# Order of the work at the start of each feed-forward stage, and of two steps of the second mixer

## The diff under test

In the first block's feed-forward stages VectorE does `turn_h` ahead of both reads of early tiles, and makes the sums of the second whole tile ahead of the two silu products (`early`). The early tiles' banks are taken in a fixed order (2, 3, then 0, 1), the first whole tile's second and sixth products go to banks 2 and 3 exchanged, and TensorE waits for the early reads of those banks before these two products. In the second block's feed-forward stages the weights of the first whole tile are loaded third, ahead of those of the half tile, and TensorE still multiplies the half tile before it. In the second block's mixer the eight spreads are made in two fours, with the first tile of the slot between them, on TensorE and on VectorE.

```diff
@@ -130,7 +130,7 @@
     def first(self, these):
         self.count(len(self.queue))
-        self.queue.sort(key=lambda entry: entry[0] not in these)
+        self.queue.sort(key=lambda entry: these.index(entry[0]) if entry[0] in these else len(these))
     def oldest(self):
         self.count(1)
@@ -379,7 +379,7 @@
         EARLY_S = 2
         N_F = D_FF // P
-        SETS = ((4, 2, 3), (5, 6, 7))
+        SETS = ((4, 3, 2), (5, 6, 7))
         PASS = ((0,), (1, 2), (3, 4), (5, 6), (7, 8), (9, 10))
@@ -390,6 +390,8 @@
         ORDER2 = (0, 1, 21) + tuple(range(2, 21))
         EARLY2 = 3
+
+        LOADS2 = (0, 1, 3, 2) + tuple(range(4, 22))
         DOWN_P = (("P1", 0, 0), ("P6", 0, 1), ("P7", 1, 0), ("P4", 1, 1), ("P5", 2, 0), ("P3", 2, 1), ("P2", 3, 0))
         def gain(name, l, c=0):
@@ -490,7 +492,8 @@
                 self.down_s(w_down, l, PASS)
             def ffn2_s(self, w_gu, w_down, l):
-                for p, f in enumerate(ORDER2):
+                for p in LOADS2:
+                    f = ORDER2[p]
                     w = min(P, D_FF2 - f * P)
                     self.cols(w_gu, l, [(0, f * P, w), (w, f * P + D_FF2, w)],
                               ("product_done", 7) if p >= EARLY2 else ("up_done", 2 if w == P else 1))
@@ -812,7 +815,7 @@
             def ffn_s(between=None):
                 gu0 = n.value("gu_ready")
-                banks.first(SETS[0][1:])
+                banks.first((2, 3))
                 for f in range(EARLY_S):
                     view, loaded = slots.next(2)
                     view = view.rearrange("p (c n) -> p c n", n=S)
@@ -823,6 +826,13 @@
                             .then_inc(sem["up_done"], 1)
                         norm_step(2 * f + half)
                 pe.wait_ge(sem["t_ready"], n("t_ready"))
+                tiles_read = banks.released()
+
+                def first_read(i):
+
+
+                    if i in (1, 5):
+                        pe.wait_ge(sem["dve_released"], tiles_read - 2 * EARLY_S + (1 if i == 1 else 2))
                 for f in range(EARLY_S, N_F):
                     slots.next(2)
@@ -838,7 +848,7 @@
                     snap0 = n.value("snapped")
                     products(((a11, b11, ra, 0, True), (s1, t1, rc, 0, True), (s2, t2, ra, 1, False),
                               (s4, b22, rc, 2, False), (s3, t3, ra, 3, False), (a12, b21, rb, 0, True),
-                              (a22, t4, ra, 4, False)), snap0)
+                              (a22, t4, ra, 4, False)), snap0, first_read if f == EARLY_S else None)
                     n("snapped", 4)
                     sum_slots.append((slots.loaded, ("product_done", n("product_done", 7)), (slots.r, None)))
                     if between:
@@ -849,10 +859,12 @@
                 n("gu_ready", gu0 + N_F - n.value("gu_ready"))
                 chunk_order[0] = (4, 5, 0, 1, 6, 7, 2, 3)
-            def products(seven, snap0):
-
-
-                for a, b_, out_, snap, start in seven:
+            def products(seven, snap0, bank_read=None):
+
+
+                for i, (a, b_, out_, snap, start) in enumerate(seven):
+                    if bank_read:
+                        bank_read(i)
                     if snap:
                         pe.wait_ge(sem["snapped"], snap0 + snap)
                     for c in range(4):
@@ -863,6 +875,9 @@
             def ffn2_s():
                 gu0, gate0, snap0 = n.value("gu_ready"), n.value("gate_ready"), n.value("snapped")
                 for p, f in enumerate(ORDER2[:EARLY2]):
+                    if p == EARLY2 - 1:
+                        slots.next(2)
+                        first_slot = (slots.r, slots.loaded)
                     view, loaded = slots.next(2)
                     view = view.rearrange("p (c n) -> p c n", n=S)
                     pe.wait_ge(*loaded)
@@ -872,7 +887,10 @@
                         norm_step(2 * p + half)
                 pe.wait_ge(sem["t_ready"], n("t_ready"))
                 for q in range(len(ORDER2) - EARLY2):
-                    slots.next(2)
+                    if q == 0:
+                        slots.r, slots.loaded = first_slot
+                    else:
+                        slots.next(2)
                     a11, a12, a21, a22 = blocks_up(slots.r)
                     i = len(sum_slots)
                     s1, s2, s3, s4 = sums_of(i, P, 4)
@@ -1165,13 +1183,15 @@
                 down(coT, CA_H, lambda k: (sem["dve_released"], weighed + k + 1))
             def mixer2():
-                def tiles_of(slots_, kind="proj_done", releaser="dve_released"):
+                def tiles_of(slots_, kind="proj_done", releaser="dve_released", between=None):
                     for tiles in slots_:
                         view, loaded = slots.next(len(tile_parts(tiles)))
                         view = view.rearrange("p (c n) -> p c n", n=S)
                         pe.wait_ge(*loaded)
                         for j, (name, i, _) in enumerate(tiles):
                             early = name == "sc" and i < 4
+                            if j == 1 and between:
+                                between()
                             if name == "kv":
                                 h_known()
                                 banks.widen()
@@ -1245,10 +1265,13 @@
                 pe.matmul(b[:, 0:N_CMP], w2s[:, layer[0], 0:P], hid[:, 0, 0:N_CMP], start=True, stop=True)
                 pe.matmul(b[0:N_CMP, 16:16 + HD], hid[:, 1, 0:N_CMP], w2s[:, layer[0], P:P + HD],
                           start=True, stop=True).then_inc(sem["attn_done"], 1)
-                for h in range(SSD_H):
-                    b = free("attn_done")
-                    spread_row(b[:, 0:S], h, 32 * (h % 4), 32, S, True, True).then_inc(sem["attn_done"], 1)
-                tiles_of(SLOTS2C[2:3])
+                def spread_sums(heads):
+                    for h in heads:
+                        b = free("attn_done")
+                        spread_row(b[:, 0:S], h, 32 * (h % 4), 32, S, True, True).then_inc(sem["attn_done"], 1)
+
+                spread_sums(range(4))
+                tiles_of(SLOTS2C[2:3], between=lambda: spread_sums(range(4, SSD_H)))
                 pe.wait_ge(sem["dve_released"], banks.released() - 2)
                 bs = [free("attn_done") for _ in range(2)]
                 for t in range(T):
@@ -1990,12 +2013,12 @@
                     tt(guT[:, f, :], e4[:, j, :], b4[:, j, :], ALU.mult).then_inc(sem["gu_ready"], 1)
                 row_factors(make_sums)
+                turn_h()
                 early_read(0)
-                turn_h()
+                early_read(1)
+                make_sums()
                 early(0)
-                early_read(1)
                 early(1)
-                make_sums()
                 for f in range(EARLY_S, N_F):
                     j = f % 4
                     ra, rb, rc = (bank[k][:, 0:P] for k in SETS[f % 2])
@@ -2515,6 +2538,8 @@
                 v.tensor_copy(kcT[:, 0:N_CMP], b[:, 0:N_CMP])
                 v.tensor_copy(vcs[0:N_CMP, :], b[0:N_CMP, 16:16 + HD]).then_inc(sem["dve_released"], 1)
                 for h in range(SSD_H):
+                    if h == 4:
+                        tiles_of([SLOTS2C[2][0:1]])
                     v.wait_ge(sem["attn_done"], n("attn_done"))
                     b = seen("dve", "attn_done")
                     stt(mT[:, h, 0:S], b[:, 0:S], cq[:, 0, h:h + 1], K("causal_t", 0, S), ALU.subtract, ALU.add)
@@ -2522,7 +2547,7 @@
                         .then_inc(sem["dve_released"], 1)
                 v.drain().then_inc(sem["exp_in"], 1)
                 less_max(nsc[:, 1, :, :], 1, 8, S)
-                tiles_of(SLOTS2C[2:3])
+                tiles_of([SLOTS2C[2][1:2]])
                 v.drain().then_inc(sem["sigmoid_in"], 1)
                 for g in sharing(NSA_H):
                     v.wait_ge(sem["attn_done"], n("attn_done"))
```

## The program it belongs to

```python
def swiglu(h, w_gu, w_down):                        # D_FF = 2816
    g, u = jnp.split(h @ w_gu, 2, axis=-1)
    return (jax.nn.silu(g) * u) @ w_down

# first block, four times in all (ffn1 and ffn2 of two layers)
x = x + HALF_STEP * swiglu(rms_norm(x, ffn_norm[l]), w_gu[l], w_down[l])

# second block: in the mixer, decay rows of 8 heads
a_cs = jnp.cumsum(a, axis=-1)
seg = a_cs[..., :, None] - a_cs[..., None, :]
decay = jnp.exp(jnp.where(causal, seg, -jnp.inf))

# second block, twice (one for each layer); D_FF_2 = 2752 = 21.5 * 128
h = rmsnorm(x, ffn_norm_w[l])
u = causal_dwconv(h @ ffn_w_up[l], ffn_conv_w[l], ffn_conv_b[l])
gate, val = jnp.split(u, 2, axis=-1)
x = x + (jax.nn.silu(gate) * val) @ ffn_w_down[l]
```

## Where the time went without the edit

| | before |
|---|---|
| median time of 3 runs | 2249.29 us (2249.14 to 2250.76) |
| time of the profiled execution | 2250.12 us |
| its span in the profile | 2248.3 us |
| PE (TensorE) busy | 2218.9 us, 99% of the span |
| DVE (VectorE) busy | 1257.0 us, 56% |
| ACT (ScalarE) busy | 529.1 us, 24% |
| POOL (GpSimd) busy | 235.9 us, 10% |
| PE share of the chain that ended last | 85% ("issue" 7%, DVE 3%) |
| granted TensorE clock | 0.997 |
| DMA | 340.11 MB, mean 151 GB/s |

### One profiled run, no edit

How to read it: one execution, slowest core, us unless ns; L and a number is a source line. 1 busy time by engine, 2 the same in 40 slices (tenths; PEclk the granted TensorE clock), 3 DMA queues, 4 the chain that set the end, 5 groups by cost and what they waited for, 6 DMA issues and landing times.

```text
span 2248.3 us, 39681 instructions
## 1 busy us (share of the span) xinstructions
PE 2218.9 (99%) x16112; PEld 2073.2 (92%) x16112; DVE 1257.0 (56%) x2656; ACT 529.1 (24%) x1402; POOL 235.9 (10%) x405
## 2 busy tenths in 40 slices
PE   8999999999999999999999999999999999999998
PEld 7999898888999999998988889999889999888998
DVE  5775325533666566632373356665748763647764
ACT  2210213401121022102322122201415510324530
POOL 1110000000111011000000001100004420003430
PEclk9999999999999999999999999999999999999999
DMA  8656653443665656564434446556536555626652
GB/s 228 169 160 182 146 151 113 119 144 113 169 170 159 179 153 170 169 167 124 151 112 133 148 131 169 160 178 140 154 104 170 160 171 145 153 92 177 169 160 92
DMA packets 540254, 340.11 MB, mean 151 GB/s; under 512 B 45180, under 2 KB 533928, under 8 KB 540072
## 3 DMA queue, kind: packets, MB, share of 16 engines
q1 hardware_dynamic: 535760, 335.46, 52.5%
q10 hardware_dynamic: 4040, 1.07, 0.2%
q0 software_dynamic: 272, 1.05, 0.1%
HBM read 336.48 MB, written 1.05 MB: 150 GB/s over the span
## 4 chain that ended last, share of the span: by engine, by line
PE 85%; issue 7%; DVE 3%; POOLq 2%; DMA 1%; POOL 1%; DVEq 1%; SPq 0%; ACT 0%; ACTq 0%
PE bank L859 27%; PE bank L636 24%; PE bank L931 15%; PE bank L695 6%; PE bank L645 4%; PE bank L1109 1%; DVE arena L1796 1%; PE bank L1100 1%; DMA ring<-in_ffn_w_gu 1%; POOLq L1753 1%; POOL arena L1755 1%; PE bank L1200 1%; PE bank L993 1%; PE bank L772 1%; DVE work L1796 1%
## 5 line engine op out<-in xcount | busy, mean ns | idle before, releaser
L636 PE MATMUL bank<-hT,ring 128*128 128x256 f32 x2016 | 444.2, 382 | 0.1
L636 PEld LDWEIGHTS bank<-hT,ring 128*128 128x128 f32 x2016 | 383.9, 191 | 54.8 <-issue 2.6
L859 PE MATMUL bank<-work,arena 128*128 128x128 f32 x2832 | 355.8, 275 | 1.9 <-ACT topw L1536 1.6
L859 PEld LDWEIGHTS bank<-work,arena 128*128 128x128 f32 x2832 | 335.5, 192 | 2.7 <-ACT topw L1536 2.0
L1796 DVE TENSOR_TENSOR arena<-ring 128x512 f32<-128x512 f32 (+1 forms) x380 | 259.2, 722 | 109.8 <-PE bank L931 84.8
L859 PE MATMUL bank<-hT,ring 128*128 128x128 f32 x1888 | 250.4, 276 | 8.4 <-DVE work L1796 5.2
L859 PEld LDWEIGHTS bank<-hT,ring 128*128 128x128 f32 x1888 | 229.7, 192 | 11.6 <-DVE work L1796 7.6
L931 PE MATMUL bank<-gates,arena 128*128 128x128 f32 x1536 | 211.1, 275 | 0.0
L931 PEld LDWEIGHTS bank<-gates,arena 128*128 128x128 f32 x1536 | 190.8, 192 | 0.5
L1384 ACT ACTIVATE hT<-xT 128x512 f32<-128x512 f32 x48 | 29.7, 628 | 588.7 <-DVE xT L1799 565.8
L636 PE MATMUL bank<-xg,ring 128*128 128x256 f32 x672 | 153.7, 385 | 1.0 <-DMA ring<-in_ffn_w_gu 1.0
(11 more groups left out here) (300 smaller groups left out, 2756.3 us busy)
## 6 DMA issues: line engine op xcount, KB each, us to landing
ring<-in_ffn_w_gu SPq DMA_DIRECT2D x176, 512.0 KB, 5.1
ring<-in_ffn_w_down SPq DMA_DIRECT2D x112, 512.0 KB, 4.5
ring<-in_ffn_w_up SPq DMA_DIRECT2D x84, 512.0 KB, 5.2
ring<-in_w_in SPq DMA_DIRECT2D x78, 512.0 KB, 5.1
ring<-in_w_in SPq DMA_DIRECT2D x26, 1024.0 KB, 5.2
ring<-in_w_out SPq DMA_DIRECT2D x16, 1024.0 KB, 4.9
ring<-in_ffn_w_down SPq DMA_DIRECT2D x32, 256.0 KB, 3.0
ring<-in_ca_w_kv SPq DMA_DIRECT2D x8, 1024.0 KB, 5.1
```

What stands on the lines that cost most here:

```text
L636: mm = pe.matmul(b[0:width, 0:S], view[:, c, a:a + width], src[:, c, :], start=(k == 0), stop=(k == C - 1))
L859: mm = pe.matmul(out_, a[:, c, :], b_[:, c, :], start=(start and c == 0), stop=(c == 3), skip_group_check=True)
```

## A guess before measuring

TensorE, busy 99% of the span, was taken to bound the kernel; 4.1 + 3.6 + 1.8 = 9.5 us of waits, plus restarts, less about 1 us returning, gave near 9.8 us: 2239.5 us, range 2236.0 to 2244.0.

## Measured

Change in run time: -0.17%.

The changed kernel takes 2245.77 us (median of 21 runs, 2245.08 to 2247.7), the kernel before 2249.68 us in the same number of runs (2248.46 to 2251.57). The ratio is 0.9983, with a 95% interval of 0.9977 to 0.999: faster by 3.9 us, where 9.8 us were forecast. The time lies above the stated range.

The account below looks back on a forecast made before the run.

Parts of the forecast that it names:

- the total of 5.2 us for h: First block: TensorE's six waits for h, 5.2 us; two of about 2.2 us put in the second block, leaving about 0.8 us.
- each restart: Whole kernel: some 0.1 us added to the gain for each of about a dozen restarts of TensorE.
- the 1.7 us of the estimate: Second block, feed-forward: loading the half tile's 0.5 MB later, at about 300 GB/s, lets the sums begin 1.7 us sooner.
- the forecast's own way to end slower: Four stages: early reads behind h delay ScalarE and TensorE's third product, about 2 us each; with lost mixer overlap, 2254 us.

## Looking back

### Why the prediction was wrong, and in what it was right

**The main cause.** The change wins about 12.9 us in the feed-forward stages and loses most of it again in the two mixers of the second block, so that 3.9 us remain. With the mixer put back as it was, and the feed-forward parts kept, the kernel took 2236.9 us; with the mixer's two fours alone it took 2257.2 us, 7.4 us more than the 2249.7 us of the kernel before. The loss goes through VectorE and ScalarE: VectorE reads a projection tile with its convolution (2.1 us) between the first four and the last four heads, so the exponential of the decay rows comes 2.1 us later behind the start of the spreads, and so do the activations queued behind it on ScalarE, up to the silu of the two tiles that TensorE multiplies next. TensorE stood 4.54 us for that silu in each layer and then ran at half clock. Against the kernel before, each mixer loses 1.9 us because the silu is used later and, with the fours alone, 1.8 us because of the half clock behind it; the rest of the 4.54 us is what TensorE had gained at the spreads. In the profiled executions of the kernel before and the changed kernel, by the starts of the same matmuls, the feed-forward stages gained 12.0 us and the two mixers lost 8.0 us. Moving that silu ahead of eight unrelated exponentials on ScalarE, with the two fours kept, took the wait away and gave 2231.1 us.

**Step by step.**

1. *TensorE bounds the kernel, so only its waits can be won.* Right: TensorE is 99% busy after the change too. But the step was applied to one side alone: which engine is the next to bound a stretch was not asked.

2. *First block: TensorE's waits for h (the input of the first whole tile) and for the weight sums of the second whole tile go, 4.1 us in four stages.* Right in mechanism, too small in size. Both waits went. In the trace of the kernel before, the distance from the start of the last early matmul to the first matmul of the first whole tile was 0.74, 1.23, 0.76 and 1.11 us where the pace is 0.22 us, together 3.0 us lost; at the second whole tile it was 1.09 us four times where the pace is 0.11 us, 3.9 us. That is 6.9 us, not 4.1; with the mixer put back, the lead over the kernel before grew by 7.7 us in these stages. Two things were mis-sized: the total of 5.2 us for h was split by taking 2.2 us for both stages of the second block, while the second block's first stage had waited only 0.63 us; and an idle time in the profile begins at the modelled end of the matmul before, so it shows 0.79 us where 0.98 us of pace is lost: the 0.1 us that the forecast added for each restart was 0.2 us there.

3. *Second block: loading the first whole tile third wins 1.7 to 1.9 us in each of two stages.* Right in mechanism, and near in the total partly by luck. VectorE's wait for the weights fell by more than the 1.7 us of the estimate: from 5.92 to 3.51 us in the last stage, where TensorE's 2.23 us went, and from 4.0 to 1.9 us in the other. There, however, TensorE had waited only 0.63 us for h, so the win ahead of that tile was 0.8 us. The stage came to 2.0 us only because a wait of 0.79 us for ScalarE's copy two products later, which the forecast did not name, went as well. Together the two stages gained about 4.5 us (2.0 and 2.4 us by the starts of the same matmuls), against the 3.6 us forecast.

4. *The new waits for the early reads are met by then.* Right: no such wait shows, and the forecast's own way to end slower, ScalarE's copies held up in these stages, did not occur.

5. *Mixer: the waits at the spreads, 1.8 us, go, as VectorE empties four banks during a projection tile.* This is the step that failed. The waits went, and the fours won even more on TensorE, since the half clock behind them went too. But VectorE had to read that projection tile ahead of the last four heads, and what hangs on those heads had no room: in the kernel before, the silu at the end of ScalarE's chain was done 0.3 us before TensorE used it. By this margin even a free removal of the waits could have brought only 0.3 us in each layer, not 0.9 (an estimate; no run shows it alone). With the tile's 2.1 us in the chain, less nearly all of that room, the silu was used 1.9 us later, and the half clock behind the new wait came on top. In the last layer TensorE gained 6.2 us on the kernel before up to the silu, of which 3.4 us were there when the spreads began, and ScalarE 1.2 us; the difference of 5.0 us, less the 0.3 us of room, is 4.7 us, and 4.54 us were waited. Leaving out the three taps of the tile (1.6 us) cut the wait to 3.41 us and the time from 2245.8 to 2241.4 us, with the silu 1.7 us earlier in each layer: to that extent VectorE's read between the fours is shown to be the cause. The waits of 0.5 us for VectorE's reads of the last heads, new in the changed kernel, went with it.

6. *About 1 us comes back as other waits.* Far too small. With the two fours alone the kernel took 7.4 us more, where 1.8 us were forecast to be won: a miss of 9.2 us, which the underestimate of the feed-forward stages (12.9 us measured, 4.1 + 3.6 us and the restarts forecast) hid in part: by luck the changed kernel is still the faster one by as much as 3.9 us.

**ScalarE's chain in numbers.** From the exponential (2.76 us) it goes through a table load (1.28 us), a silu (1.48 us), a table load, eight exponentials (4.0 us), a table load and the silu that TensorE needs (0.63 us): 12.86 us, of which the three table loads are 3.85 us. The Trainium skill, "ScalarE: Activation LUTs", section "What ACT_TABLE_LOAD costs", gives 1283 ns for the load, and the trace agrees (1.28 us for each). It adds a drain and comes to about 2.66 us for every switch; here from the end of the exponential at 1962.41 us to the start of the silu at 1963.73 us only 1.32 us passed, so for this chain the measurement decides and a switch costs 1.3 us.

**The clock's share.** In layer 0 the granted clock was 0.50, which is 1.2 GHz, from 1617.1 to 1623.9 us, in layer 1 from 1972.1 to 1975.5 us, both times beginning inside the 4.54 us in which TensorE stood. By the starts of the same matmuls in the two traces this took back 2.8 and 1.5 us more, after the waits. The kernel before had 3.4 us at 0.50 in each layer as well, behind the 0.9 us wait at the spreads, which cost half of that, 1.7 us. With the silu moved first the clock stayed at 1.00 through both mixers. The Trainium skill, "TensorE: Matmul & The Clock Gate", section "Part 1: The HAM clock gate", says that half clock is the state of an idle engine and that activity releases it; the traces agree in that every stretch at 0.50 in the mixers began in a wait or within 1.2 us behind one, and a wait of 0.9 us was enough.

### What to carry to other kernels

Before counting an engine's wait as winnable, look at the next thing that this engine waits for or just does not wait for: if another engine delivers it with 0.3 us to spare, 0.3 us is all that can be won there. When work is put between two halves of a loop to fill one engine's gap, price it on every engine that shares the loop: 2.1 us of VectorE's time ahead of the last four heads made TensorE's next input 2.1 us later. And the length of a wait is not its price: of the 4.54 us that TensorE stood, 1.9 us were lost against the kernel before, to which the half clock behind it came; the price is read from the starts of the same matmuls in both traces. Where an in-order queue such as ScalarE's holds the item that the bounding engine needs behind work that nobody waits for, move the item first; here that was worth 14.7 us on top of the change, and it also let two silus share one table load.

### What the runs showed of the hardware

- A short wait can be followed by a loss larger than itself. The 0.9 us at the spreads, behind twelve matmuls with 32 rows of weights, was followed by 3.4 us at a granted clock of 0.50 in both layers, in the kernel before and with the mixer put back, a loss of 1.7 us each time. Waits of 0.4 to 0.8 us between matmuls with 128 rows of weights in the feed-forward stages of the kernel before were followed by none (granted clock 1.00 there).
- The same wait had different prices: 4.54 us of standing was followed by matmuls at half clock up to 1623.9 us in layer 0 and 1975.5 us in layer 1 of the same execution, 2.8 and 1.5 us of loss. What decides between them stays open. The wait of 1.91 us at the last feed-forward stage in the run with the fours alone was followed by a drop (0.63 over 2050 to 2053 us), one of 2.23 us at the same place in the kernel before was not (1.00 throughout).
